# Output projection of a four-layer kernel: a third block prepared ahead of the loop, weight loads asked for earlier, and the first two blocks' reciprocal sums turned on TensorE instead of read from memory

## The chip, the cores and the metric

The kernel runs on one core of one Trainium2 chip. The metric is the device time of one execution in microseconds (us), lower is better; the number reported is the median of several runs.

## The reference, cut to what matters

The program computes two transformer blocks of two layers each, 1024 tokens wide in the model dimension (`DM`). Each of the four layers ends in the same stage: the outputs of its heads ("mixed") are multiplied by a gate through silu, projected by `w_out`, added to the residual and normalised.

```python
# first block, each layer (the last layer keeps the 1024 latent tokens only, 8 blocks of 128; the first has 1280, 10 blocks)
y_l = jnp.concatenate([yr_l * jax.nn.silu(rg_l), ya_l * jax.nn.silu(ag_l), yn_l * jax.nn.silu(ng_l)], axis=-1) @ w_out
x = _layer_norm(DEEPNORM_ALPHA * x + gate[:, None] * y_l, ln_g, ln_b)

# second block, each layer (1024 tokens, 8 blocks)
mixed = jnp.concatenate([_merge(out_fox), _merge(out_sb), _merge(out_mla), _merge(out_mem)], axis=-1)
y = jnp.einsum('bsc,cd->bsd', mixed * jax.nn.silu(gate), w_out[l])
h_res = _layer_norm_2(DEEPNORM_ALPHA_2 * h_res + y, ln_g[l], ln_b[l])
```

The softmax of the attention heads is not divided by its sums when the heads are computed. The reciprocals of the sums are kept, and the output stage multiplies by them: one number per head and token.

## The kernel before

`mixed_out` (L2860) is the output stage. It is called four times; the text below calls the calls stage A (first block, first layer, 10 blocks of 128 tokens), B (first block, second layer, 8 blocks), C and D (second block, both layers, 8 blocks each). A and B have `ncm = 3`: the first three of the eight 128-row parts of the mixed rows come finished from another stage ("ready" rows, scratch `YG`), the other five need the reciprocal sums. C and D have `ncm = 0`: the ready rows are parts 2 and 3, the other six need the sums, and all eight go through the gate. All products are done in two-part precision: each operand is rounded (`mo_wh`, `mo_yh`) and the rest kept (`mo_wl`, `mo_yl`), and three matmuls add up one product, so a block of tokens is 8 parts x 2 halves x 3 = 48 matmuls of 128x512.

The five engines run their own written-out orders and meet at counters. Per block `t` of 128 tokens:

- The DMA queue of SyncE (SP) brings the gate rows (`gates_of`), the head rows (`rows_of`, from scratch `YCM`) and the reciprocal sums, spread over 64 partitions each by a broadcasting read of scratch `RCP` (`sums_of`, L2928, two DMAs), for A and B also the ready rows (`grown`). All of these are two buffers deep. `row` (L2935) brings the residual rows `mo_x`, also two deep.
- ScalarE (ACT): `tanh` of the gate (L2984), `upper` rounds the gated rows (L3006), `norm` applies the layer norm's scale and offset (L3011), `store` sends the result of the block before.
- GpSimd (POOL): `divided` multiplies the head rows by the reciprocal sums (L3063), `power` makes the inverse square root (L3083, L3085), `lower` takes the rest after rounding (L3078), `shift` adds the norm's offset vector (L3090).
- VectorE (DVE): `opened` finishes silu (L3154), `gated` multiplies gate and rows into `mo_yT` (L3174), `summed` reads the product from PSUM, adds the residual and makes the statistics (A and B: L3186, L3188; C and D: L3188 alone; then L3191 to L3197), `scaled` multiplies by the norm's vector (L3203). `split` takes the rest of a weight part (L3211); there are eight.
- TensorE (PE): `first_two` runs blocks 0 and 1 together, part by part as the weights arrive, then `product(t)` from block 2 on (L3116 to L3118).

What the prediction turns on is the queue of loads and the loop. `load(t)` on SP, word for word, and the loop on DVE:

```python
def load(t):                                   # SP, t = 2 .. nblk - 1, one after the other
    u = t % 2
    sp.wait_ge(yt.sem, yt.nth(t - 1))          # gated(t - 2) is done
    gates_of(t, y_in.on(u))
    rows_of(yt_in[:, u], t, 0, nt, y_in.on(u))
    sums_of(t, y_in.on(u))
    ...
    sp.wait_ge(z_ok.sem, z_ok.nth(t - 1))      # summed(t - 2) has made its sum
    row(t)
...
for t in range(nblk):                          # DVE; ACT: tanh, upper, norm, store; POOL: divided, power, lower, shift
    summed(t)
    if t + 2 < nblk:
        gated(t + 2)
    scaled(t)
```

`y_in` counts up when gate rows, head rows and sums have all landed; `tanh(t)` and `divided(t)` wait for it, `gated(t)` waits for both of these. `z_ok` is given by the residual add of `summed` (L3188). So SP issues the loads of block t + 1 right behind `row(t)`, that is when `summed(t - 2)` has given `z_ok`. For blocks 0 and 1 the loads are issued in a separate order ahead of the loop (`late_in`, `ready_in`, `gate_in`), and the same queue carries weight chunks 2 and 3 (each two parts, 1 MB), the residual rows 0 and 1, and the norm's vectors between these and `load(2)`.

Chunks 0 and 1 of the weights are loaded before the stage, by the attention stage's SP queue: `inputs.weights.load` stands in front of the stores of groups `NG - 4` and `NG - 3` (L2645), and waits until the last head has been split (`lo`), because the chunks land in the region of the heads' inputs. The attention stage ends by making the reciprocals (`an_rcp`, L2825), turning them on TensorE and storing them to scratch `RCP` (L2655).

## Time and profile before

| | before |
|---|---|
| median of 3 runs | 4597.92 us |
| lowest and highest | 4594.42 and 4603.12 us |
| profiled execution, its own time | 4608.81 us |
| profiled execution, span of the trace | 4607.0 us |
| granted TensorE clock, mean over the span | 0.932 of full speed |
| PE busy over the span | 3973.1 us (86%) |
| DVE busy over the span | 2697.5 us (59%) |
| POOL busy over the span | 1584.5 us (34%) |
| ACT busy over the span | 1533.3 us (33%) |
| stage A, about 1386 to 1536 us: PE, DVE, POOL busy | 120.0, 99.9, 82.0 of 150 us |
| stage B, about 2821 to 2945 us | 97.2, 81.3, 65.0 of 124 us |
| stage C, about 3669 to 3797 us | 98.1, 72.6, 68.6 of 128 us |
| stage D, about 4481 to 4607 us | 98.0, 73.1, 68.6 of 126 us |

The span is the profiled core's time from its first instruction to its last; the execution's own time has 1.8 us more around it. Busy shares over the span mix many stages with different limits. The four output stages are 528 us of the 4607, so a row of one of them has to be read inside its own window. "Idle before" in a row of the timeline is the time in which that engine did nothing just before the instruction, with what ended the wait.

### The profile page before, as it was taken

What the parts mean: (1) busy time and instruction counts of PE and PEld (TensorE: products, weight loads), DVE (VectorE), ACT (ScalarE), POOL (GpSimd) and SP (SyncE); (2) the same over time, 40 slices, a digit from 0 to 9 for tenths busy, and PEclk for the clock granted to TensorE, in tenths of its full rate; (3) what the DMA queues carried; (4) which work ended last, traced back from release to release, by engine and by line L of the source; (5) the groups of instructions that cost most, each with busy time, mean ns of one, the idle gap of its engine ahead of it and who ended that gap; (6) DMA issues with size and microseconds to landing.
All of it is one profiled execution on the core that took longest, in us unless ns stands there. A gap on an engine that the chain in (4) does not pass through costs nothing. (4 is left out here: it accounts for less than half of the span.)

```text
span 4607.0 us, 105344 instructions
## 1 busy us (share of the span) xinstructions
PE 3973.1 (86%) x44004; PEld 3107.6 (67%) x44004; DVE 2697.5 (59%) x4502; ACT 1533.3 (33%) x2727; POOL 1584.5 (34%) x1276
## 2 busy tenths in 40 slices
PE   6999788877998699978885998689879888987888
PEld 4878688855666587758884676578635667863566
DVE  3466355555666547545555665765576656557665
ACT  1233233324552123323332653210155621014562
POOL 2233144412015423314442112665242255523315
PEclk8999899988999899989997999789988989998998
DMA  5445533352236454553224244533412464341246
GB/s 190 159 169 187 172 88 85 85 204 53 58 92 198 145 162 174 207 163 77 77 74 155 48 99 132 191 101 109 142 42 62 113 179 129 111 138 55 60 106 181
DMA packets 572614, 572.36 MB, mean 124 GB/s; under 512 B 150728, under 2 KB 470364, under 8 KB 570132
## 3 DMA queue, kind: packets, MB, share of 16 engines
q1 hardware_dynamic: 444628, 488.21, 35.2%
q10 hardware_dynamic: 127616, 78.95, 6.0%
q8 instruction: 264, 4.33, 0.4%
q14 instruction: 106, 0.87, 0.1%
HBM read 378.80 MB, written 192.42 MB: 124 GB/s over the span
## 5 line engine op out<-in xcount | busy, mean ns | idle before, releaser
L1096 PE MATMUL pr_acc<-hH,pr_wh 128*128 128x512 f32 (+1 forms) x1288 | 482.9, 375 | 0.0
L1097 PE MATMUL pr_acc<-hL,pr_wh 128*128 128x512 f32 (+1 forms) x1288 | 466.6, 362 | 0.0
L1098 PE MATMUL pr_acc<-hH,pr_wl 128*128 128x512 f32 (+1 forms) x1288 | 466.2, 362 | 0.0
L2753 ACT ACTIVATE an_p<-an_p,an_stat 128x1280 f32<-128x1280 f32 (+5 forms) x372 | 339.6, 914 | 136.8 <-DVE an_stat L2810 133.6
L2706 PE MATMUL an_t<-ident,an_p 128*128 128x128 f32 x2152 | 314.0, 282 | 35.9 <-ACT an_pT L2760 23.2
L2487 POOL TENSOR_TENSOR an_kl<-mo_w,an_kh 128x1280 fp32r<-128x1280 f32 (+3 forms) x36 | 79.3, 2202 | 760.2 <-DVE an_qh L2477 760.0
L2806 DVE CUSTOM_DVE_ANT_0 an_p<-an_s,an_mask 128x256 f32<-128x256 f32 (+8 forms) x308 | 275.0, 893 | 101.3 <-PE an_s L2689 64.4
L1465 POOL TENSOR_TENSOR sp_sl<-sp_w,sp_sh 128x512 fp32r<-128x512 f32 x172 | 246.0, 1437 | 196.6 <-DVE sp_sh L1540 178.2
L2706 PEld LDWEIGHTS an_t<-ident,an_p 128*128 128x128 f32 x2152 | 237.6, 142 | 110.0 <-ACT an_pT L2760 45.9
L2004 DVE TENSOR_TENSOR rk_tu<-rk_tu,rk_ps 128x512 f32<-128x512 f32 x300 | 189.3, 682 | 199.3 <-PE rk_ps L1828 199.3
L1140 POOL TENSOR_TENSOR pr_wl<-pr_w,pr_wh 128x1024 fp32r<-128x1024 f32 x58 | 143.3, 2471 | 469.0 <-DVE pr_wh L1160 469.0
L2065 POOL TENSOR_TENSOR rk_ml<-rk_g,rk_lmask 128x256 f32<-128x256 f32 x300 | 210.8, 728 | 268.6 <-PE rk_ps L1814 267.3
L2734 PE MATMUL an_oacc<-an_pT,an_v 128*64 128x256 f32 (+1 forms) x2352 | 294.4, 374 | 5.1 <-ACT an_pT L2760 2.2
L1374 PE MATMUL sp_acc<-sp_ch,sp_sh 128*128 128x512 f32 x728 | 285.4, 392 | 7.6 <-POOL sp_sl L1465 7.6
L1096 PEld LDWEIGHTS pr_acc<-hH,pr_wh 128*128 128x128 f32 x1288 | 246.0, 191 | 57.9 <-issue 20.5
L1375 PE MATMUL sp_acc<-sp_cl,sp_sh 128*128 128x512 f32 x728 | 285.0, 392 | 0.0
L1376 PE MATMUL sp_acc<-sp_ch,sp_sl 128*128 128x512 f32 x728 | 284.8, 391 | 0.0
L3116 PE MATMUL mo_ps<-mo_wh,mo_yh 128*128 128x512 f32 x544 | 224.9, 414 | 64.9 <-POOL mo_yl L3078 29.9
L1097 PEld LDWEIGHTS pr_acc<-hL,pr_wh 128*128 128x128 f32 x1288 | 245.8, 191 | 38.0 <-issue 1.0
L1098 PEld LDWEIGHTS pr_acc<-hH,pr_wl 128*128 128x128 f32 x1288 | 245.3, 190 | 38.0
L2817 DVE COPY an_pT<-an_t 128x512 f32<-128x512 f32 (+3 forms) x272 | 165.8, 618 | 176.1 <-PE an_t L2706 173.8
L2760 ACT COPY an_pT<-an_t 128x512 f32<-128x512 f32 (+3 forms) x340 | 177.5, 539 | 240.5 <-PE an_t L2706 239.0
(378 smaller groups left out, 9774.7 us busy)
## 6 DMA issues: line engine op xcount, KB each, us to landing
CHK<-ri_out SPq DMA_DIRECT2D x24, 1920.0 KB, 8.0
rk_in<-CHK SPq DMA_DIRECT2D x240, 128.0 KB, 2.5
pr_w<-in_w_in ACTq DMA_DIRECT2D x58, 512.0 KB, 4.3
UT<-pr_out SPq DMA_DIRECT2D x45, 640.0 KB, 4.5
sp_w<-in_w_in ACTq DMA_DIRECT2D x50, 512.0 KB, 5.3
U<-sp_c SPq DMA_DIRECT2D x100, 256.0 KB, 2.0
mod_w<-in_w_mod SPq DMA_DIRECT2D x16, 1024.0 KB, 8.0
mo_w<-in_w_out SPq DMA_DIRECT2D x16, 1024.0 KB, 8.2
```

The source lines that it names most:

```text
L1096: nc.tensor.matmul(out, wh[:, u, k, 0:m], hi, start=(k == 0), stop=False)
L1097: nc.tensor.matmul(out, wh[:, u, k, 0:m], lo, start=False, stop=False)
L1098: ins = nc.tensor.matmul(out, wl[:, u, k, 0:m], hi, start=False, stop=(k == KT - 1))
L1374: nc.tensor.matmul(to, sH[:, a, k, :], cH[:, i, k, :], start=(k == 0), stop=False)
L1375: nc.tensor.matmul(to, sH[:, a, k, :], cL[:, i, k, :], start=False, stop=False)
L1376: ins = nc.tensor.matmul(to, sL[:, a, k, :], cH[:, i, k, :], start=False, stop=(k == H - 1))
L1465: g.tensor_tensor(sL[:, slot(q, i)], weight(q, i), sH[:, slot(q, i)], ALU.subtract).then_inc(w_lo.sem, 1)
L2706: ins = nc.tensor.transpose(bank[:, j * P:(j + 1) * P], Pm[:, n % NPM, j, col:col + P], ident[:])
L2734: ins = nc.tensor.matmul(to, V[:, c % 2, blocks[n][k], :], by_query(PT[:, buffer(n, k), :], a)[:, part, :], start=(k == 0), stop=(k == len ...
L2753: nc.scalar.activation(row, row, ACT.Exp, bias=stat[:, n % NPM, j, 1:2], scale=heads[groups[n][0]].scale, accum_out=total[:, sum_column(n, ...
L2806: V_.tensor_tensor_reduce(out=Pm[:, n % NPM, j, 0:width], in0=scores_at(m, width), in1=extra, scale=1.0, scalar=-3.0e38, op0=ALU.add, op1= ...
L3116: nc.tensor.matmul(bank(t, n), YH[:, y, k, :], WH[:, k, cols], start=begin, stop=False)
```

## The change

Five things are changed, in all four output stages and in the attention stage that runs before each.

1. In the attention stage the loads of weight chunks 0 and 1 stand in front of the stores of groups `NG - 6` and `NG - 5` instead of `NG - 4` and `NG - 3`. The wait for the last head's split stays in front of them.
2. Blocks 0 and 1 no longer read their sums from `RCP`. DVE copies the reciprocals, which the attention stage left in SBUF, into a wide tile with each number repeated 64 times (`mo_wide_sums`), TensorE turns the tile into two PSUM banks that blocks 2 and 3 use later, and `gate_normed` on DVE multiplies the opened gate by them. POOL's `divided(0)` and `divided(1)` and four broadcasting DMAs go. The eight warm-up matmuls at the stage's start go too.
3. The `mo_yl` of the ready rows of blocks 0 and 1 (`lower_ready`) is made on DVE instead of POOL.
4. Block 2 is prepared ahead of the loop: `tanh(2)` stands between weight casts on ACT, `gated(2)` on DVE between the split of chunk 2 and the split of chunk 3.
5. The loop prepares block `t + 3` in round `t` instead of block `t + 2`, on ACT, POOL and DVE. On ACT `norm(t)` now stands in front of `upper(t + 3)`. `load(t)` on SP is as before, and so are its waits.

```diff
@@ attention, SP
-                    if kind == "store" and x in (NG - 4, NG - 3):
+                    if kind == "store" and x in (NG - 6, NG - 5):
...
-                        inputs.weights.load(sp, x - NG + 4)
+                        inputs.weights.load(sp, x - NG + 6)
@@ mixed_out, SP, ahead of the loop
...
                         rows_of(yt_in[:, t, a - ncm:b - ncm], t, a - ncm, b - ncm, late_in[t].sem)
-                    sums_of(t, late_in[t].sem)
@@ mixed_out, ACT
                 rounded(2, 1)
+                tanh(2)
                 rounded(3, 0)
+                upper(2)
                 rounded(3, 1)
                 for t in range(nblk):
-                    if t + 2 < nblk:
-                        tanh(t + 2)
-                        upper(t + 2)
+                    if t + NY < nblk:
+                        tanh(t + NY)
                     norm(t)
+                    if t + NY < nblk:
+                        upper(t + NY)
                     if t:
                         store(t - 1)
@@ mixed_out, POOL
-                lower_ready(0)
-                lower_ready(1)
-                divided(0)
                 lower_later(0)
-                divided(1)
                 lower_later(1)
+                divided(2)
+                lower(2)
                 pool.wait_ge(cst.sem, cst.after(1))
                 for t in range(nblk):
-                    if t + 2 < nblk:
-                        divided(t + 2)
+                    if t + NY < nblk:
+                        divided(t + NY)
                     power(t)
-                    if t + 2 < nblk:
-                        lower(t + 2)
+                    if t + NY < nblk:
+                        lower(t + NY)
                     if t + 1 < nblk:
                         shift(t)
@@ mixed_out, TensorE
-                warm(core, ps[:, 3072:3328], 4)
+                for t in range(2):
+                    pe.wait_ge(wd.sem, wd.nth(t + 1))
+                    for i in range(nsum):
+                        two = wide[:, t, 2 * i:2 * i + 2, :].rearrange("p h d -> p (h d)")
+                        ins = nc.tensor.transpose(spread(t)[:, i * P:(i + 1) * P], two, core.ident[:])
+                    ins.then_inc(bc.sem, 1)
                 first_two()
@@ mixed_out, DVE
+                def lower_ready(t):
+                    dve.wait_ge(yr_hi.sem, yr_hi.nth(t + 1))
+                    V.tensor_tensor(YL[:, t, first], YT[:, t, first], YH[:, t, first], ALU.subtract).then_inc(yr_lo.sem, 1)
+
+                def gate_normed(t):
+
+                    dve.wait_ge(bc.sem, bc.nth(t + 1))
+                    for i in range(len(later)):
+                        rows, sums = summed_part(i)
+                        spread_i = spread(t)[:, sums.start * P:sums.stop * P].rearrange("p (k t) -> p k t", t=P)
+                        ins = V.tensor_tensor(gt[:, t, rows], gt[:, t, rows], spread_i, ALU.mult)
+                    ins.then_inc(gn.sem, 1)
+                    dve.wait_ge(gn.sem, gn.nth(t + 1))
...
+                for t in range(2):
+                    V.tensor_copy(wide[:, t], heads_rcp[:, :, t:t + 1].to_broadcast([P, 2 * nsum, HD])).then_inc(wd.sem, 1)
                 split(0, 0)
...
-                for i in (2, 3):
-                    for j in range(2):
-                        split(i, j)
+                split(2, 0)
+                split(2, 1)
+                gated(2)
+                split(3, 0)
+                split(3, 1)
                 dve.wait_ge(cst.sem, cst.after(1))
                 for t in range(nblk):
                     summed(t)
-                    if t + 2 < nblk:
-                        gated(t + 2)
+                    if t + NY < nblk:
+                        gated(t + NY)
                     scaled(t)
```

`NY` is 3. The instructions stand as follows in stage A. DVE, from the split of chunk 1's second part to the first statistics of the loop, before (`mo_wl` is a weight part's rest, `mo_gate` the opened gate, `mo_yT` the gated rows, `mo_z` the sum):

```order
L3211 TENSOR_TENSOR mo_wl<-mo_w,mo_wh 128x1024
L3154 SCALAR_TENSOR_TENSOR mo_gate<-mo_tanh,mo_gate 128x640
L3165 SCALAR_TENSOR_TENSOR mo_yT<-mo_gate,mo_ycm 128x640
L3211 TENSOR_TENSOR mo_wl<-mo_w,mo_wh 128x1024 x4
L3186 TENSOR_TENSOR mo_z<-mo_ps,mo_vecs 128x1024
L3188 SCALAR_TENSOR_TENSOR mo_z<-mo_x,mo_z 128x1024
L3191 BN_STATS mo_small<-mo_z 128x6 x2
```

and now:

```order
L3231 TENSOR_TENSOR mo_wl<-mo_w,mo_wh 128x1024
L3185 SCALAR_TENSOR_TENSOR mo_yT<-mo_gate,mo_ycm 128x640
L3231 TENSOR_TENSOR mo_wl<-mo_w,mo_wh 128x1024 x2
L3160 SCALAR_TENSOR_TENSOR mo_gate<-mo_tanh,mo_gate 128x640
L3194 SCALAR_TENSOR_TENSOR mo_yT<-mo_gate,mo_ycm 128x640
L3231 TENSOR_TENSOR mo_wl<-mo_w,mo_wh 128x1024 x2
L3206 TENSOR_TENSOR mo_z<-mo_ps,mo_vecs 128x1024
L3208 SCALAR_TENSOR_TENSOR mo_z<-mo_x,mo_z 128x1024
L3211 BN_STATS mo_small<-mo_z 128x6 x2
```

The last two splits moved behind one pair of gate and row operations, that of block 2, which stood after the first sum before; the splits now wait for what that pair waits for.

ACT, from the cast of block 1's late rows to the second round of the loop, before (`mo_wh` and `mo_yh` are casts of weights and gated rows, `mo_z` the norm):

```order
L2996 CAST mo_yh<-mo_yT 128x640
L3020 CAST mo_wh<-mo_w 128x1024 x3
L2984 ACTIVATE mo_tanh<-mo_gate 128x640
L3006 CAST mo_yh<-mo_yT 128x1024
L3011 ACTIVATE mo_z<-mo_z,mo_small 128x1024
L2984 ACTIVATE mo_tanh<-mo_gate 128x640
L3006 CAST mo_yh<-mo_yT 128x1024
L3011 ACTIVATE mo_z<-mo_z,mo_small 128x1024
L3015 DMA XA<-mo_z 128x1024
```

and now:

```order
L3003 CAST mo_yh<-mo_yT 128x640
L3027 CAST mo_wh<-mo_w 128x1024
L2991 ACTIVATE mo_tanh<-mo_gate 128x640
L3027 CAST mo_wh<-mo_w 128x1024
L3013 CAST mo_yh<-mo_yT 128x1024
L3027 CAST mo_wh<-mo_w 128x1024
L2991 ACTIVATE mo_tanh<-mo_gate 128x640
L3018 ACTIVATE mo_z<-mo_z,mo_small 128x1024
L3013 CAST mo_yh<-mo_yT 128x1024
```

The tanh and the cast of block 2 moved up between the weight casts, the tanh that opens the loop is now that of block 3, and in each round the norm moved ahead of the cast.

SP, from the late rows of block 0 to the first residual rows, before (`mo_rcp` is the spread of the sums):

```order
L2922 DMA mo_ycm<-YCM 128x5x128
L2928 DMA mo_rcp<-RCP 64x5x128 x2
L2917 DMA mo_gate<-UT 128x3x128
L2917 DMA mo_gate<-UT 128x2x128
L2922 DMA mo_ycm<-YCM 128x5x128
L2928 DMA mo_rcp<-RCP 64x5x128 x2
L2407 DMA mo_w<-in_w_out 128x2x1024 x2
L2935 DMA mo_x<-in_XC 128x1024 x2
```

and now:

```order
L2930 DMA mo_ycm<-YCM 128x5x128
L2925 DMA mo_gate<-UT 128x3x128
L2925 DMA mo_gate<-UT 128x2x128
L2930 DMA mo_ycm<-YCM 128x5x128
L2407 DMA mo_w<-in_w_out 128x2x1024 x2
L2943 DMA mo_x<-in_XC 128x1024 x2
```

Four DMAs of the sums left this piece. The gate of block 1 and the weights moved up by them; everything from the first `load` on stands in the same order as before.

## Rows read from the trace of the kernel before

**Rows 1.** One line's group: L3191, first and last start, stages A, B, C, D.

```profile
L3191 DVE BATCH_NORM_STATS2 mo_small<-mo_z x20: 675/686/696, 1423.4 to 1526.1; 128x6 f32<-128x512 f32 x20
...
L3191 DVE BATCH_NORM_STATS2 mo_small<-mo_z x16: 676/686/696, 2856.6 to 2936.0; 128x6 f32<-128x512 f32 x16
...
L3191 DVE BATCH_NORM_STATS2 mo_small<-mo_z x16: 675/686/695, 3710.1 to 3788.0; 128x6 f32<-128x512 f32 x16
...
L3191 DVE BATCH_NORM_STATS2 mo_small<-mo_z x16: 674/686/698, 4519.6 to 4598.0; 128x6 f32<-128x512 f32 x16
```

**Rows 2.** Timeline of PE, stage A: start us, duration, instruction, idle before.

```profile
1409.50 0.63 PE L3118 MATMUL mo_ps<-mo_wh,mo_yl 128*128 128x512 f32 x1
1409.93 0.63 PE L3116 MATMUL mo_ps<-mo_wh,mo_yh 128*128 128x512 f32 x1
...
1422.88 0.39 PE L3117 MATMUL mo_ps<-mo_wl,mo_yh 128*128 128x512 f32 x1
1423.11 0.39 PE L3118 MATMUL mo_ps<-mo_wh,mo_yl 128*128 128x512 f32 x1
1430.35 0.80 PE L3116 MATMUL mo_ps<-mo_wh,mo_yh 128*128 128x512 f32 x1 [6.86 <-POOL mo_yl L3078]
```

**Rows 3.** Timeline of SP's queue, stage A: one round's residual rows.

```profile
1458.19 0.35 SPq L2935 DMA_DIRECT2D mo_x<-in_XC  x1
```

**Rows 4.** Timeline of ACT, stage A, one round.

```profile
1466.66 0.74 ACT L2984 ACTIVATE mo_tanh<-mo_gate 128x640 f32<-128x640 f32 x1 [2.87 <-DMA mo_rcp<-RCP]
1473.23 1.05 ACT L3006 CAST mo_yh<-mo_yT 128x1024 fp32r<-128x1024 f32 x1 [5.82 <-DVE mo_yT L3174]
...
1474.18 1.24 ACT L3011 ACTIVATE mo_z<-mo_z,mo_small 128x1024 f32<-128x1024 f32 x1
```

**Rows 5.** Timeline of POOL, stage A, the same round.

```profile
1468.65 2.57 POOL L3063 TENSOR_TENSOR mo_ycm<-mo_ycm,mo_rcp 128x640 f32<-128x640 f32 x1
1471.68 1.06 POOL L3083 TENSOR_TENSOR mo_small<-mo_small,minus_half 128x1 f32<-128x1 f32 x1 [0.46 <-DVE mo_small L3197]
1472.82 0.42 POOL L3085 TENSOR_TENSOR mo_small<-mo_small 128x1 f32<-128x1 f32 x1
1474.36 2.38 POOL L3078 TENSOR_TENSOR mo_yl<-mo_yT,mo_yh 128x1024 fp32r<-128x1024 f32 x1 [1.11 <-ACT mo_yh L3006]
1477.90 2.40 POOL L3090 TENSOR_TENSOR mo_z<-mo_z,mo_vecs 128x1024 f32<-128x1024 f32 x1 [1.16 <-DVE mo_z L3203]
```

**Rows 6.** Timeline of DVE, stage A: the same round, then the last blocks.

```profile
1472.37 0.82 DVE L3174 SCALAR_TENSOR_TENSOR mo_yT<-mo_gate,mo_ycm 128x640 f32<-128x640 f32 x1
1475.45 2.37 DVE L3203 TENSOR_TENSOR mo_z<-mo_z,mo_vecs 128x1024 f32<-128x1024 f32 x1 [2.26 <-ACT mo_z L3011]
1477.75 1.21 DVE L3186 TENSOR_TENSOR mo_z<-mo_ps,mo_vecs 128x1024 f32<-128x1024 f32 x1
1478.99 2.40 DVE L3188 SCALAR_TENSOR_TENSOR mo_z<-mo_x,mo_z 128x1024 f32<-128x1024 f32 x1
...
1516.22 1.29 DVE L3191 BATCH_NORM_STATS2 mo_small<-mo_z 128x6 f32<-128x512 f32 x2
...
1520.21 1.22 DVE L3203 TENSOR_TENSOR mo_z<-mo_z,mo_vecs 128x1024 f32<-128x1024 f32 x1 [2.21 <-ACT mo_z L3011]
```

**Rows 7.** Timelines of SP and ACT, stage C: a round's residual rows, its tanh.

```profile
3731.90 0.34 SPq L2935 DMA_DIRECT2D mo_x<-HA  x1
...
3741.29 1.06 ACT L2984 ACTIVATE mo_tanh<-mo_gate 128x1024 f32<-128x1024 f32 x1 [2.08 <-DMA mo_rcp<-RCP]
```

**Rows 8.** Timeline of ACT, stage A: the tanh of block 2.

```profile
1417.97 0.74 ACT L2984 ACTIVATE mo_tanh<-mo_gate 128x640 f32<-128x640 f32 x1 [8.48 <-DMA mo_rcp<-RCP]
```

**Rows 9.** Stage A, 3 us by engine; last PEclk, DMA share, GB/s.

```profile
1405.00:1408.00 3.00, 0.39 (x1) 0.00 (x0) 2.33 (x3) 2.07 (x3) 1.27 (x1) 0.50 1.04 418
```

**Rows 10.** Timelines of SP and POOL, end of the attention before stage C.

```profile
3642.69 13.49 SPq L2653 DMA_DIRECT2D YCM<-an_oT  x6
...
3644.34 2.38 POOL L2494 TENSOR_TENSOR an_qh<-mo_w,an_qh 64x1024 fp32r<-64x1024 f32 x1
```

More of the change, by code:

```diff
@@ L2400, in __init__ @@
         self.OT = core.sb(s, "an_oT", [P, NOUT, 2 * P])
-        self.rcpT = core.sb(s, "an_rcpT", [sums, P])
+        self.rcp, self.rcpT = core.sb(s, "an_rcp", [P, sums]), core.sb(s, "an_rcpT", [sums, P])
         self.loaded = [core.move(f"mo_w_loaded{c}") for c in range(self.CHUNKS)]
@@ L2557, in attention @@
         rank = [sum(other.row < head.row for other in heads) for head in heads]
-        total, rcp = core.sb(s, "an_sum", [P, NT]), core.sb(s, "an_rcp", [P, NT])
+        total, rcp = core.sb(s, "an_sum", [P, NT]), inputs.weights.rcp
         mask = core.sb(s, "an_mask", [P, TT + P])
@@ L2873, in mixed_out @@
     ready_in = [core.move(f"mo_ready_in{t}") for t in range(2)]
-    late_in = [core.move(f"mo_late_in{t}", len(later) + 2) for t in range(2)]
+    late_in = [core.move(f"mo_late_in{t}", len(later)) for t in range(2)]
     y_in, x_in, yg_in = core.landing("mo_y_loaded", per=3 + len(gates)), core.landing("mo_x_loaded"), core.landing("mo_yg_loaded")
@@ L2886, in mixed_out @@
     y_hi, y_lo = core.counter("mo_y_rounded"), core.counter("mo_y_split")
+    bc, gn = core.counter("mo_sums_spread"), core.counter("mo_gate_normed")
+    wd = core.counter("mo_sums_wide")
     with ExitStack() as s:
@@ L2902, in mixed_out, with spread @@
         first = slice(*ready)
+        wide = core.sb(s, "mo_wide_sums", [P, 2, 2 * nsum, HD])
+        heads_rcp = weights.rcp[:].rearrange("p (h t) -> p h t", h=2 * nsum)
+        def spread(t):
+            return ps[:, (2 + t) * 1024:(2 + t) * 1024 + nsum * P]
         def summed_part(i):
@@ L3056, in divided @@
                     u = t % 2
-                    if t < 2:
-                        pool.wait_ge(late_in[t].sem, late_in[t].after(1))
-                    else:
-                        pool.wait_ge(y_in.on(u), y_in.step(t - 2, u))
+                    pool.wait_ge(y_in.on(u), y_in.step(t - 2, u))
                     for i in range(len(later)):
@@ L3064, in divided @@
                     ins.then_inc(yn.sem, 1)
-                def lower_ready(t):
-                    pool.wait_ge(yr_hi.sem, yr_hi.nth(t + 1))
-                    nc.gpsimd.tensor_tensor(YL[:, t, first], YT[:, t, first], YH[:, t, first], ALU.subtract).then_inc(yr_lo.sem, 1)
                 def lower_later(t):
@@ L3161, in gated_later @@
                 def gated_later(t):
-                    dve.wait_ge(yn.sem, yn.nth(t + 1))
+                    dve.wait_ge(late_in[t].sem, late_in[t].after(1))
                     for i, (a, b) in enumerate(later):
@@ L3172, in gated @@
                     dve.wait_ge(yr_lo.sem, yr_lo.nth(2))
-                    dve.wait_ge(yn.sem, yn.nth(t + 1))
+                    dve.wait_ge(yn.sem, yn.nth(t - 1))
                     V.scalar_tensor_tensor(YT[:, u, ncm:NK, :], gt[:, u], 0.5, yt_in[:, u], ALU.mult, ALU.mult).then_inc(yt.sem, 1)
@@ L3211, in split @@
                     V.tensor_tensor(WL[:, 2 * c + j, :], W[:, c, j], WH[:, 2 * c + j, :], ALU.subtract).then_inc(w_lo.sem, 1)
+                for t in range(2):
+                    V.tensor_copy(wide[:, t], heads_rcp[:, :, t:t + 1].to_broadcast([P, 2 * nsum, HD])).then_inc(wd.sem, 1)
                 split(0, 0)
-                split(0, 1)
                 if ncm:
+                    lower_ready(0)
+                    split(0, 1)
+                    lower_ready(1)
+                    opened(0)
+                    gate_normed(0)
                     split(1, 0)
-                    opened(0)
                     gated_later(0)
+                    opened(1)
+                    gate_normed(1)
                     split(1, 1)
-                    opened(1)
                     gated_later(1)
                 else:
+                    split(0, 1)
                     opened(0)
                     gated_ready(0)
+                    gate_normed(0)
+                    lower_ready(0)
                     opened(1)
                     gated_ready(1)
+                    gate_normed(1)
+                    lower_ready(1)
+                    gated_later(0)
                     split(1, 0)
-                    gated_later(0)
                     split(1, 1)
                     gated_later(1)
-                for i in (2, 3):
-                    for j in range(2):
-                        split(i, j)
+                split(2, 0)
[3 more added lines that the diff above has]
+                split(3, 1)
                 dve.wait_ge(cst.sem, cst.after(1))
@@ L3235, in _ @@
                     summed(t)
-                    if t + 2 < nblk:
-                        gated(t + 2)
+                    if t + NY < nblk:
+                        gated(t + NY)
                     scaled(t)
     spent([(x, 1) for x in w_in + gate_in + ready_in + late_in] + [(w_hi, NK), (w_lo, NK), (cst, 1), (chain, (NS // 2 + 2) * nblk)]
-          + [(y_in, nblk - 2), (x_in, nblk)] + [(yg_in, nblk - 2 if ncm else 0), (yr, 0 if ncm else 2), (yr_hi, 2), (yr_lo, 2)]
+          + [(y_in, nblk - 2), (x_in, nblk)] + [(yg_in, nblk - 2 if ncm else 0), (yr, 0 if ncm else 2), (yr_hi, 2), (yr_lo, 2), (bc, 2), (gn, 2), (wd, 2), (yn, nblk - 2)]
           + [(stored[u], (nblk + NZ - 1 - u) // NZ) for u in range(NZ)]
-          + [(x, nblk) for x in (y_hi, y_lo, th, gm, yn, yt, mm, z_ok, st, pw, nb, nrm, sc, fin)])
+          + [(x, nblk) for x in (y_hi, y_lo, th, gm, yt, mm, z_ok, st, pw, nb, nrm, sc, fin)])
 def first_heads(core, last):
```

## The prediction

> **What bounds the kernel now.** I read the busy table by stage first, then one line's group over each of the four output stages, then one round of the loop engine by engine. A measurement of this kernel can tell about 0.2% (9 us) from no change. The first view says that PE is busy 77 to 80% of an output stage, so neither PE nor any other engine is simply full. Line L3191 starts right behind a block's sum. Its first and last start [rows 1], less 0.65 us (the last start is the second of a pair), give the time from the first block's sum to the last one's: 102.0 us in A, 78.8 in B, 77.3 in C, 77.8 in D.
>
> In that time a round costs 11.6 us in A, against 48 matmuls 0.23 us apart = 11.0 us on PE [rows 2]. The little that is over is a chain: gated rows on DVE, cast on ACT (1.05), norm on ACT (1.24) [rows 4], so that DVE stands idle for 2.26 us before it may scale [rows 6]. The loads do not bound a round now, and this is what to look at. SP issues the residual rows at 1458.19 [rows 3], when a sum is made, and the loads of the next block but two right behind them. They land at 1466.66, when tanh starts [rows 4]: **8.5 us after the sum**. In C it is 3731.90 to 3741.29, 9.4 us [rows 7]. The product of gate and rows that needs them runs at 1472.37 [rows 6], a round later, so 8.5 us are hidden behind other work.
>
> The second thing to see is the start of a stage. Block 2's loads land at 1417.97, after ACT has idled 8.48 us [rows 8], and PE idles 6.86 us before block 2 [rows 2] and then runs at the lower clock (0.43 us from matmul to matmul, 1.2 GHz) for some nine of them: 9 x 0.2 = 1.8 us more. This gap is what the change goes for.
>
> **The change, part by part.**
>
> *The loop, one block further ahead.* load(t + 3) on SP stands behind row(t + 2), and that waits for the sum of round t. Before, round t prepared block t + 2, whose loads had been issued a round earlier. Now round t prepares block t + 3, whose loads are issued when that same round has just made its sum. DVE stands in its queue at the product of gate and rows, with the scaling of this round and the sum of the next behind it; ACT stands in tanh, with norm(t) behind it; POOL stands in the multiply by the sums, with power(t) behind it. So one round is now a closed loop that goes through memory. From the sum of round t at 0, in A and B: loads landed 8.5 [rows 3, 4]; POOL multiplies by the sums, 2.57 beside a busy DVE [rows 5], less with DVE idle for most of it, I take 2.1: 10.6; power 1.06 + 0.42 with the steps between them, 1.6 [rows 5]: 12.2; norm 1.24 [rows 4]: 13.5; scale, 1.22 with POOL idle [rows 6]: 14.8; the next sum's first half 1.21: 16.0; its second half 2.40, since POOL is at its subtraction (2.38) and shift (2.40) then [rows 5, 6]: **18.4 us**. DVE's own work on the gate (0.8 + 0.82) runs beside POOL's and ends before it matters. In C and D: loads 9.4 [rows 7], the multiply is six parts instead of five, 2.6, power about 2.0 in two wider steps, norm 1.24, scale 1.22, the sum one instruction of 1.22, with 0.3 for steps between: **18.0 us**. These hold for all rounds that prepare a block: 7 in A, 5 each in B, C and D, 22 in all.
>
> The ends of the stages. In A and B the last two sums come at DVE's own pace: from 1516.22 to the end of the scaling at 1521.43 are 5.2 us, then 1.21 and 2.40 [rows 6], 8.9 a block. A: 7 x 18.4 + 2 x 8.9 = 146.6, against 102.0, **+44.6**. B: 5 x 18.4 + 17.8 = 109.8 against 78.8, **+31.0**. In C and D the last product decides: four rounds 72.0, its low half ready 18.8 after the fifth sum (norm ends at 15.3, cast 1.05, subtraction 2.38), product 11.0 + 1.8 at the lower clock, sum 1.2: 104.8 against 77.3 and 77.8, **+27.5** and **+27.0**. Together **+130 us**. The norm ahead of the cast is counted in this: it would save DVE one cast, 1.05 us, in a round that the old chain bounds, and here takes it off the way to the next sum.
>
> *Block 2 ahead of the loop.* Its product of gate and rows now stands in front of the split of weight chunk 3 on DVE. Block 2's loads come last in a full queue (DMA share above 1 and 418 GB/s [rows 9]). Four DMAs of the sums are gone from it, 0.64 MB: 1.6 us earlier at 418 GB/s, and more with their short packets, up to 4; I take 3 for A and B and about 4 for C and D. So they land at 1415.0 in A; tanh 0.74, opening 0.8, product 0.82, with the multiply on POOL beside it: 1417.6; split 1.22: 1418.9. Only then may PE go on with parts 6 and 7 of block 0: 12 matmuls at the lower clock 5.2, sum 2.4: 1426.5, against 1423.4 before [rows 1]. **+3 us** in A and in B, about 0 in C and D, **+6** in all. The gap before block 2 becomes a gap before part 6, and the first sum, which opens the closed loop, is no earlier.
>
> *Sums through TensorE, ready rows' subtraction on DVE, no warm-up.* DVE gets two copies (640 or 768 wide), two or more multiplies and two subtractions per stage, each near 0.8 [rows 6], some 4 to 5 us; PE gets 10 or 12 transposes and loses eight matmuls; POOL loses six instructions. All of that ends before block 2's loads land, which ends the prologue: ACT now idles 8.48 us before them [rows 8]. I count 0. If that cover went, it would cost up to 5 us a stage; the earlier rows of blocks 0 and 1 could give back as much, but block 2 stops that.
>
> *Weights asked for sooner.* Chunks 0 and 1 feed work that is followed by an idle PE anyway: no gain. The cost: SP waits for the last head's split with the stores of groups NG - 6 and later behind it. In front of C, that split ends at 3646.72, while SP issues six stores from 3642.69 to 3656.18 [rows 10], so the wait is under 4.1 us, with four output buffers as cover. I take 0, and 0 to 4 a stage for the range.
>
> Sum: 130 + 6 = 136 us. The profiled execution took 4608.8, so it would take 4745; on the median of 4597.9 that is **4734 us**, slower by 3%.
>
> **The rule on the shared port.** Beside each other, DVE's half sum takes 2.40 and the scaling 2.37, alone 1.22 [rows 6]. DVE starts at 1478.99, POOL's shift ends at 1480.30, DVE ends 1.09 later [rows 5, 6]. The Trainium skill, "SBUF — State Buffer", section "SBUF: two separate sides", says that VectorE and GpSimd share one pair of ports as an exclusive lock, held for a whole instruction, and the later one blocks fully. By that rule, the trace agrees, no smooth sharing; a round would come out at either end below.
>
> **Rivals.**
>
> *Slower still: the lock is lost twice.* The second half sum meets POOL's subtraction and, if POOL goes first again, its shift as well: 16.0 in the round, POOL busy from 14.6 to 17.0 and on to 19.4, then 1.1: 20.4 instead of 18.4. For it: two POOL instructions stand back to back there. Against: DVE waits already when the second would start. 12 rounds x 2 = 24 more: 4758. Chance 0.12.
>
> *The loads land sooner than in the rows,* because they no longer run beside a round's other traffic. 512 KB of residual rows and 3 x 320 KB are 1.5 MB, 3.5 us at 418 GB/s [rows 9], the floor; halfway, 6 us, the round is 16 and 22 x 2.6 = 57 us less: 4677. Against: in the rows the queue was nearly free too. Chance 0.06. The Trainium skill, "DMA: Bandwidth & Descriptors", section "Anatomy of one DMA — SWDGE (gpsimd) path", gives about 2.0 us plus bytes over 436e3 per us. By that, an estimate of 5.4 us for the 1.5 MB, and a total of about 4665; the 8.5 us measured speak against it.
>
> *Faster, as meant.* If the loads of block t + 3 were there when round t wants them, PE would be the bound: no gap before block 2 (6.86 + 1.8, four stages: 35 us) and rounds of 11.0 instead of 11.6 (22 x 0.6 = 13): 4550. It needs a landing within 1.7 us of the sum (18.4 - 8.5 = 9.9 us is the rest of the round, 11.6 the old one), where the nearest row has 8.5. It remains only if I misread SP's order, or if something lets the loads go before the sum. Chance 0.05.
>
> *No effect in sum,* a small exposure that the prologue pays: it would take rounds within 0.5 us of the old ones, 0.02.
>
> **How the numbers follow.** Forecast 4734, chance 0.75. Per round I trust the sum to -1.7 (power and multiply at their shortest, a half sum undisturbed) and +1.5: 22 rounds are -37 and +33; the prologue adds -6 to +8. So 4695 to 4775 holds the forecast nearly whole and the lock rival; left out are the sooner landing, faster and the small exposure, 0.13. Faster by over 0.2%: 0.05. Within: 0.02. Slower: 0.93.
>
> **What would show it.** Right: L3208's sums 18 us apart in all four stages; in front of tanh a wait on the sums' DMA of about 7 us in every round; DVE idle some 9 us in front of its products and scalings; PE idle 5 to 7 us before each block from block 3 on, restarting at the lower clock; block 0's parts 6 and 7 waiting for a split that stands behind block 2's product. Wrong: rounds under 13 us; tanh of block t + 3 starting less than 4 us after the sum; or an attention stage that got longer, which would make the early weights the cause.

## The result and the profile after

| | before | after |
|---|---|---|
| median | 4596.17 us | 4724.4 us |
| lowest and highest | 4588.75 and 4603.12 us | 4722.23 and 4728.67 us |
| span of the profiled execution | 4607.0 us | 4720.1 us |
| granted TensorE clock, mean | 0.932 | 0.927 |

The changed kernel is slower: ratio 1.0277, interval 1.0263 to 1.0290, 128 us on the medians, where 136 was forecast. The spans are only 113 us apart: the profiled execution of before took 4608.8 us, 12.6 above the median and more than any run in the table, and that of after lies 2.2 us below its median. The stages alone differ by 125.6 us, as the next table shows, so outside them the profiled execution of after is 12.5 us shorter. No run tells what makes that difference; it is as large as the 12.6 us.

One line's group over the four stages, first and last start of the statistics, answers to [rows 1]:

```profile
L3211 DVE BATCH_NORM_STATS2 mo_small<-mo_z x20: 675/686/696, 1421.1 to 1564.2; 128x6 f32<-128x512 f32 x20
...
L3211 DVE BATCH_NORM_STATS2 mo_small<-mo_z x16: 676/686/697, 2892.4 to 2996.7; 128x6 f32<-128x512 f32 x16
...
L3211 DVE BATCH_NORM_STATS2 mo_small<-mo_z x16: 675/685/696, 3766.3 to 3872.2; 128x6 f32<-128x512 f32 x16
...
L3211 DVE BATCH_NORM_STATS2 mo_small<-mo_z x16: 675/686/695, 4605.3 to 4711.1; 128x6 f32<-128x512 f32 x16
```

Less 0.65 us as in the prediction, a stage takes 142.5, 103.6, 105.2 and 105.2 us from its first sum to its last. In the tables below "first" is the time from a stage's start (its first weight cast) to the first statistics, "loop" that from the first sum to the last, both in us.

| | A first, loop | B | C | D | sum first | sum loop |
|---|---|---|---|---|---|---|
| before | 36.6, 102.0 | 34.9, 78.8 | 40.4, 77.3 | 38.2, 77.7 | 150.1 | 335.8 |
| after | 38.9, 142.5 | 36.8, 103.6 | 41.4, 105.2 | 37.9, 105.2 | 155.0 | 456.5 |

So the loops hold +120.7 us and the starts +4.9: 125.6, beside 128 on the medians. Now one round in stage A, engine by engine. SP's queue, one round's residual rows, the first loads behind them, and the residual rows of the next round (answers to [rows 3]):

```profile
1457.03 0.35 SPq L2943 DMA_DIRECT2D mo_x<-in_XC  x1
1457.43 0.96 SPq L2925 DMA_DIRECT2D mo_gate<-UT  x2
...
1475.49 0.35 SPq L2943 DMA_DIRECT2D mo_x<-in_XC  x1
```

ACT, the same round (answers to [rows 4]):

```profile
1466.44 0.74 ACT L2991 ACTIVATE mo_tanh<-mo_gate 128x640 f32<-128x640 f32 x1 [13.04 <-DMA mo_rcp<-RCP]
1469.68 1.24 ACT L3018 ACTIVATE mo_z<-mo_z,mo_small 128x1024 f32<-128x1024 f32 x1 [2.50 <-POOL mo_small L3088]
```

POOL, the same round (answers to [rows 5]):

```profile
1466.49 1.56 POOL L3070 TENSOR_TENSOR mo_ycm<-mo_ycm,mo_rcp 128x640 f32<-128x640 f32 x1 [7.25 <-DMA mo_rcp<-RCP]
1468.01 1.13 POOL L3086 TENSOR_TENSOR mo_small<-mo_small,minus_half 128x1 f32<-128x1 f32 x1
1469.22 0.43 POOL L3088 TENSOR_TENSOR mo_small<-mo_small 128x1 f32<-128x1 f32 x1
1471.93 2.44 POOL L3081 TENSOR_TENSOR mo_yl<-mo_yT,mo_yh 128x1024 fp32r<-128x1024 f32 x1 [2.29 <-ACT mo_yh L3013]
1474.34 3.35 POOL L3093 TENSOR_TENSOR mo_z<-mo_z,mo_vecs 128x1024 f32<-128x1024 f32 x1
```

DVE, from the end of one sum to the next (answers to [rows 6]):

```profile
1454.89 2.12 DVE L3208 SCALAR_TENSOR_TENSOR mo_z<-mo_x,mo_z 128x1024 f32<-128x1024 f32 x1
...
1467.21 1.52 DVE L3160 SCALAR_TENSOR_TENSOR mo_gate<-mo_tanh,mo_gate 128x640 f32<-128x640 f32 x1 [8.40 <-ACT mo_tanh L2991]
1468.77 0.83 DVE L3194 SCALAR_TENSOR_TENSOR mo_yT<-mo_gate,mo_ycm 128x640 f32<-128x640 f32 x1
1470.95 1.23 DVE L3223 TENSOR_TENSOR mo_z<-mo_z,mo_vecs 128x1024 f32<-128x1024 f32 x1 [1.36 <-ACT mo_z L3018]
1472.10 1.22 DVE L3206 TENSOR_TENSOR mo_z<-mo_ps,mo_vecs 128x1024 f32<-128x1024 f32 x1
1473.35 2.11 DVE L3208 SCALAR_TENSOR_TENSOR mo_z<-mo_x,mo_z 128x1024 f32<-128x1024 f32 x1
```

This is the closed loop of the prediction. The sum ends at 1457.01, SP issues at 1457.03, and all three engines stand until the reciprocal sums of the block three further on have landed at 1466.4. Each has that wait in its own row: 13.04 us on ACT, which had nothing to do from 3.6 us before the sum's end, 7.25 on POOL, 8.40 on DVE through ACT's tanh. Before, POOL and DVE had none there and ACT 2.87. Then come the scaling and the half sums, and the queue is let go again, 18.46 us after the last time.

What PE makes of it, in its timeline of stage A (waits from part 6 of block 0 on; answers to [rows 2]):

```profile
1412.90 0.77 PE L3117 MATMUL mo_ps<-mo_wh,mo_yh 128*128 128x512 f32 x1 [6.68 <-DVE mo_wl L3231]
...
1416.28 0.79 PE L3117 MATMUL mo_ps<-mo_wh,mo_yh 128*128 128x512 f32 x1 [0.48 <-DVE mo_wl L3231]
...
1437.75 0.80 PE L3117 MATMUL mo_ps<-mo_wh,mo_yh 128*128 128x512 f32 x1 [5.68 <-POOL mo_yl L3081]
...
1456.07 0.76 PE L3117 MATMUL mo_ps<-mo_wh,mo_yh 128*128 128x512 f32 x1 [5.50 <-POOL mo_yl L3081]
```

The 6.86 us in front of block 2 are gone. There are 6.68 us in front of part 6 of block 0 instead, waiting for a weight split, and 3.8 to 6.5 in front of each block that a round prepares. DVE's timeline names what stood before that split:

```profile
1409.26 1.50 DVE L3160 SCALAR_TENSOR_TENSOR mo_gate<-mo_tanh,mo_gate 128x640 f32<-128x640 f32 x1 [9.16 <-ACT mo_tanh L2991]
1410.79 0.82 DVE L3194 SCALAR_TENSOR_TENSOR mo_yT<-mo_gate,mo_ycm 128x640 f32<-128x640 f32 x1
1411.53 1.22 DVE L3231 TENSOR_TENSOR mo_wl<-mo_w,mo_wh 128x1024 fp32r<-128x1024 f32 x1
```

The row of this line in the profile's costliest groups sums it up. PE's idle time in front of these matmuls was 64.9 us before:

```profile
L3116 PE MATMUL mo_ps<-mo_wh,mo_yh 128*128 128x512 f32 x544 | 224.9, 414 | 64.9 <-POOL mo_yl L3078 29.9
```

and is 146.9 us now:

```profile
L3117 PE MATMUL mo_ps<-mo_wh,mo_yh 128*128 128x512 f32 x544 | 240.8, 443 | 146.9 <-POOL mo_yl L3081 109.3
```

### The profile page after: what moved, and what is told of

It reads as the page before. It is cut to its first block and busy times, and to the rows that moved or that the text cites. A ratio compares the mean times of both kernels' runs of the same rounds, so it can differ in the third digit from the quotient of the medians.

```text
span 4720.1 us, 105368 instructions
## 1 busy us (share of the span) xinstructions
PE 3995.7 (85%) x44016; PEld 3119.5 (66%) x44016; DVE 2707.3 (57%) x4530; ACT 1533.3 (32%) x2727; POOL 1558.8 (33%) x1256
## 3 DMA queue, kind: packets, MB, share of 16 engines
q1 hardware_dynamic: 438740, 485.33, 33.8%
## 5 line engine op out<-in xcount | busy, mean ns | idle before, releaser
L3117 PE MATMUL mo_ps<-mo_wh,mo_yh 128*128 128x512 f32 x544 | 240.8, 443 | 146.9 <-POOL mo_yl L3081 109.3
```

Of the source, the lines that this page charges most:

```text
L3117: nc.tensor.matmul(bank(t, n), YH[:, y, k, :], WH[:, k, cols], start=begin, stop=False)
```

## The experiments

The theory: the loop is slow because load(t + 3) is issued behind the sum of round t, which is the round that needs it. Nothing else in the change costs more than a few us. The rivals: the distance of three itself, the norm ahead of the cast, the sums through TensorE, the early weights. Edits are against the changed kernel unless said.

**1. The loads let go before the sum.** Everything of the change stays; SP issues a block's loads ahead of the wait for the sum.

```diff
                         grown(t, yg_in.on(u))
-                    sp.wait_ge(z_ok.sem, z_ok.nth(t - 1))
-                    row(t)
...
+                load(2)
                 for t in range(2, nblk):
-                    load(t)
+                    if t + 1 < nblk:
+                        load(t + 1)
+                    sp.wait_ge(z_ok.sem, z_ok.nth(t - 1))
+                    row(t)
```

> The changed kernel with one thing moved on SP: the loads of block t + 1 (gate rows, head rows, sums, ready rows) are issued in front of the wait for the sum of block t - 2 and the residual rows of block t, not behind it. Nothing else differs. Theory (a round is closed through memory, because the loads leave only when the round's own sum is made): the loads leave a round earlier, tanh no longer waits on the sums' DMA, PE bounds the rounds at about 11.0 us. From first to last sum about 93 us in A and 70 to 72 in B, C, D, where the changed kernel has 142.5, 103.6, 105.2, 105.1; the first sums stay some 5 us late in all. Total about 4571 us, between 4560 and 4590. Rival (the order of work on DVE, ACT and POOL makes the round long, not the loads): over 4690.

Measured: 4570.8 us, ratio 0.9950 (0.9932 to 0.9969). The order of a few lines on one queue is worth some 150 us (0.9950 against 1.0277). The loops are 95.2, 72.3, 68.4, 68.3. A round in stage A on ACT and on PE:

```profile
1452.87 0.74 ACT L2993 ACTIVATE mo_tanh<-mo_gate 128x640 f32<-128x640 f32 x1 [1.11 <-DMA mo_rcp<-RCP]
1460.85 1.25 ACT L3020 ACTIVATE mo_z<-mo_z,mo_small 128x1024 f32<-128x1024 f32 x1 [7.24 <-POOL mo_small L3090]
```

```profile
1414.74 0.77 PE L3119 MATMUL mo_ps<-mo_wh,mo_yh 128*128 128x512 f32 x1 [7.74 <-DVE mo_wl L3233]
...
1418.13 0.80 PE L3119 MATMUL mo_ps<-mo_wh,mo_yh 128*128 128x512 f32 x1 [0.48 <-DVE mo_wl L3233]
```

These two are PE's last waits of the stage; from block 2 on PE never waits in any of the four stages, most rounds are 11.25 us long in A and B and 11.5 in C and D, and the distance of three does what it was made for. The order of SP's queue is the cause. What is left is the wait for the split, 7.74 us, and the first sums are the latest of all kernels: 40.5, 36.9, 42.1, 39.4.

**2. The loads still behind the sum, but ahead of the residual rows.** `row(t)` goes behind `load(t + 1)`, both behind the wait for `z_ok`.

```diff
-                    sp.wait_ge(z_ok.sem, z_ok.nth(t - 1))
-                    row(t)
...
+                load(2)
                 for t in range(2, nblk):
-                    load(t)
+                    sp.wait_ge(z_ok.sem, z_ok.nth(t - 1))
+                    if t + 1 < nblk:
+                        load(t + 1)
+                    row(t)
```

> The changed kernel with SP's order inside a round turned: behind the wait for the sum come first the loads of block t + 1 and then the 512 KB of residual rows of block t, which are needed a round later. Theory: the loads land sooner by the residual rows' issue (0.4 us) and by what their data holds up on the DMA engines (512 KB at 418 GB/s, 1.2 us), about 1.5 us in each of 22 rounds, so about 33 us less: 4691, between 4675 and 4705. Rival (the landing is not what closes the round): 4724 within noise. A second rival (only the issue time counts, the data flow beside each other): 22 x 0.4 = 9 us less, 4715.

Measured: 4695.6 us, ratio 1.0222 (1.0205 to 1.0240). SP and ACT in stage A:

```profile
1453.46 0.89 SPq L2925 DMA_DIRECT2D mo_gate<-UT  x2
...
1456.85 0.49 SPq L2943 DMA_DIRECT2D mo_x<-in_XC  x1
```

```profile
1460.89 0.74 ACT L2993 ACTIVATE mo_tanh<-mo_gate 128x640 f32<-128x640 f32 x1 [11.07 <-DMA mo_rcp<-RCP]
```

In this round the landing took 7.4 us instead of 9.4, but the changed kernel's round shown above is its slowest in A. On the mean the loads land 7.6 to 8.8 us after the sum, in the changed kernel 8.1 to 9.9, so 0.5 to 1.1 us sooner; the loops are 435.7 us in sum instead of 456.5, 0.95 us a round. The theory had 1.5 a round and its second rival 0.4: the truth lies between. The 512 KB of residual rows in front explain a small part of the landing only; most of it stays with the loads themselves.

**3. The loop's distance back to two**, block 2 still prepared ahead, the norm behind the cast again.

```diff
                     summed(t)
-                    if t + NY < nblk:
-                        gated(t + NY)
+                    if 0 < t < nblk - 2:
+                        gated(t + 2)
...
```

The same is done to ACT's tanh and cast and to POOL's multiply and subtraction.

> The changed kernel with the loop's distance set back: round t prepares block t + 2 (round 0 none, since block 2 is prepared ahead of the loop), with ACT's tanh and cast ahead of the norm as before. Early weights, sums through TensorE and block 2 ahead of the last weight splits stay. Theory: the rounds return to 11.6 us, tanh is hidden again; the gap of PE before block 2 is gone, but block 3 is prepared only in round 1, so PE waits about 2 to 3 us for it. About 4 us less per stage, 5 more for the late first sums: about 4585, between 4575 and 4600. Rival (sums through TensorE or the early weights cost in the loop or in the attention stage): over 4600.

Measured: 4588.3 us, ratio 0.9996 (0.9985 to 1.0007). The loops are those of before or a little less (99.5, 76.1, 77.6, 76.5), the first sums later than before in sum (154.5 against 150.1). The whole loss was in the distance, as long as the loads stay behind the sum. The norm's place went back with it; experiment 7 tries that part by itself. The rest of the change nets to nothing.

**4. The sums through TensorE, the early weights, no warm-up, alone.** Experiment 3 with `tanh(2)`, `divided(2)`, `lower(2)`, `upper(2)` and `gated(2)` back in the loop's round 0.

```diff
-                divided(2)
-                lower(2)
...
                 split(2, 1)
-                gated(2)
                 split(3, 0)
```

> The kernel before with two parts of the change: weights asked for sooner, and blocks 0 and 1's sums through TensorE (with the subtraction of the ready rows on DVE and without warm-up). Block 2 and the loop are as before. Theory (these parts cost nothing and shorten the start): PE's gaps inside the first two blocks (3.4 and 3.1 us in A, 3.7 in B, 1.0 and 3.0 in C) shrink, first sums 3 to 7 us earlier in each stage, about 18 us less in all: 4578, between 4568 and 4590. Rival (covered by something else, the stage is paced by block 2's loads): 4596 within noise.

Measured: 4571.7 us, ratio 0.9948 (0.9930 to 0.9965). Against before the loops are the same (102.1, 78.8, 77.3, 77.3), and the first sums come 6.9, 5.9, 6.5 and 5.3 us sooner: 24.6 us, the whole gain. PE's waits in front of a product in stage A:

```profile
1397.14 0.50 PE L3112 MATMUL mo_ps<-mo_wh,mo_yh 128*128 128x512 f32 x1 [0.95 <-POOL mo_yl L3073]
...
1416.55 0.80 PE L3112 MATMUL mo_ps<-mo_wh,mo_yh 128*128 128x512 f32 x1 [6.86 <-POOL mo_yl L3078]
```

The wait before block 2 is the old 6.86 us to the hundredth. But it is reached sooner. In the kernel before PE had two waits for the late rows of blocks 0 and 1:

```profile
1402.92 0.50 PE L3116 MATMUL mo_ps<-mo_wh,mo_yh 128*128 128x512 f32 x1 [3.37 <-POOL mo_yl L3073]
...
1408.48 0.79 PE L3116 MATMUL mo_ps<-mo_wh,mo_yh 128*128 128x512 f32 x1 [3.09 <-POOL mo_yl L3073]
```

Now there is one of 0.95, and block 2's loads land 26.5 us after the stage's start, not 31.2. I had counted this part at nothing.

**5. Block 2's preparation behind all weight splits and casts**, loop as in the change.

```diff
-                tanh(2)
                 rounded(3, 0)
-                upper(2)
                 rounded(3, 1)
+                tanh(2)
+                upper(2)
...
-                gated(2)
                 split(3, 0)
                 split(3, 1)
+                gated(2)
```

> The changed kernel with only block 2's preparation moved behind all weight casts and splits; loads and loop as changed. Theory: first sums 6 to 9 us earlier per stage, the closed rounds unchanged at 17 to 18 us; from the first sum on nothing can catch up, so the gain comes out whole: 4724 - 28 = 4696, between 4688 and 4706. Rival (the closed rounds hide an earlier first sum): 4715 to 4724.

Measured: 4690.2 us, ratio 1.0222 (1.0200 to 1.0243), so 0.55% or some 25 us below the changed kernel; 34 us on the medians, of two chips. The first sums are 34.8, 32.6, 33.8, 32.7: 21 us less where the theory had 28, and that is the price of a split that waits behind a load it doesn't need. So the theory was wrong where it said that nothing else in the change costs more than a few us.

**6. Both mends together**, the edits of 1 and 5.

> The kernel with the loads a round ahead (as in e_loads_ahead) and, besides, block 2's tanh, cast and product of gate and rows moved behind all weight casts and splits, still ahead of the loop. Theory (the first sum is late in e_loads_ahead because the splits of weight chunk 3 stand behind block 2's product and so behind its loads): first sums about 30 us after the stage's start as in e_sums_only (29.7, 29.0, 33.9, 32.9) instead of 40.5, 36.9, 42.1, 39.4, the rounds as in e_loads_ahead, about 1 us of a gap before block 2. Per stage 6 to 9 us less than e_loads_ahead: about 4542, between 4532 and 4555. Rival (block 2's preparation holds the first sum anyway, since summed(0) stands behind it on DVE): 4560 to 4571.

Measured: 4549.3 us, ratio 0.9910 (0.9885 to 0.9935), and on another chip, run again under the name of experiment 10, 4540.6 us, ratio 0.9900 (0.9883 to 0.9917). It beats both kernels, the one before by 0.9 to 1.0%. First sums 36.4, 30.8, 34.3, 33.3 (134.8 in sum), loops 95.0, 74.1, 70.7, 70.5 (310.3): against before 15.3 and 25.5 us less, 41 together, where the ratios say 41 and 46. The theory had first sums as early as in experiment 4, and in C and D they nearly are; in A they come at 36.4 us instead of 29.7, since the first sum still stands behind block 2's product on DVE. So its rival was right in part.

**7. The norm ahead of the cast, alone.** Experiment 4 with the order of ACT's queue of the change.

```diff
                     if t + 2 < nblk:
                         tanh(t + 2)
-                        upper(t + 2)
                     norm(t)
+                    if t + 2 < nblk:
+                        upper(t + 2)
```

> e_sums_only with ACT's norm(t) in front of the cast of block t + 2, nothing else. Theory: DVE's idle time before the scaling falls from 2.26 to about 1.2 us, but the cast and the low half of block t + 2 come 1.2 us later, and with only two blocks in flight PE then waits for them: a pair of rounds is at least 8.2 (low half ready after the sum) + 11.0 (product) + 3.7 (sum) = 22.9 us in A and B, 11.45 a round instead of 11.6, and near 11.0 instead of 11.4 in C and D. About 6 us less than e_sums_only: 4566, between 4558 and 4572. Rival (the idle time goes whole, 1 us in each of 22 rounds down to PE's 11.0): 4555. Rival (the later low half costs more than it gives): over 4573.

Measured: 4577.0 us, ratio 0.9970 (0.9956 to 0.9984), no gain: its loops are 104.8, 81.5, 80.3, 79.3, each 2 to 3 us longer than in experiment 4. DVE in stage A:

```profile
1453.86 1.23 DVE L3219 TENSOR_TENSOR mo_z<-mo_z,mo_vecs 128x1024 f32<-128x1024 f32 x1 [1.36 <-ACT mo_z L3018]
1457.04 1.23 DVE L3202 TENSOR_TENSOR mo_z<-mo_ps,mo_vecs 128x1024 f32<-128x1024 f32 x1 [1.96 <-PE mo_ps L3115]
```

The wait for the norm fell from 2.26 to 1.36 us, and the time came back at once as a wait of 1.96 us for the product, which starts later because its low half now stands behind the norm. A round in the middle of A is 11.68 us long instead of 11.61. The rest of the loss is at the two ends: PE waits 8.38 us instead of 6.86 before block 2, and the last round is 10.45 us instead of 9.23. The theory of a small gain fell; the rival held.

**8. The early weights taken back**, in the kernel of experiment 4.

```diff
-                    if kind == "store" and x in (NG - 6, NG - 5):
+                    if kind == "store" and x in (NG - 4, NG - 3):
```

> e_sums_only with the weight loads back in front of the stores of groups NG - 4 and NG - 3. Theory (chunks 0 and 1 were in time in the kernel before, no cast waited for them): no difference, 4572 within 5 us. Rival (the early weights carry part of what e_sums_only gains): 4577 to 4590.

Measured: 4557.9 us, ratio 0.9938 (0.9919 to 0.9957). The interval overlaps that of experiment 4 (0.9930 to 0.9965), but the medians of two chips are 14 us apart, so the question went to one chip:

**9. The early weights taken back** in the kernel of experiment 6, by the same edit, and **10.** its partner, experiment 6 unchanged.

> The same kernel with the loads of weight chunks 0 and 1 back in front of the stores of groups NG - 4 and NG - 3. Theory (the early weights are worth nothing, since the stage is set by block 2's landing): within 5 us of its partner. Rival (they cost time, as the median of 4558 against 4572 of two different chips hints: the stores behind the wait are late and the stage after them too): 8 to 14 us below its partner, 4538 or so.

> The order of loads ahead with block 2's preparation behind the weights, once more as it was, as the partner on this chip of the next kernel and of the one before. Both theories: 4549, ratio 0.991.

Measured: 4543.1 us and 0.9897 (0.9881 to 0.9914) with late weights, 4540.6 us and 0.9900 (0.9883 to 0.9917) with early ones. The same: the early weights neither pay nor cost more than this measurement can tell, some 0.2%.

**11. Block 3's loads held until block 2's have landed**, in the kernel of experiment 6, because PE still waits before block 2 and the two blocks' loads share the queue.

```diff
                 for t in range(2, nblk):
+                    if t == 2:
+                        sp.wait_ge(y_in.on(0), y_in.step(0, 0))
                     if t + 1 < nblk:
                         load(t + 1)
```

> The order of loads ahead with block 2's preparation behind the weights, and one wait more on the load queue: the loads of block 3 are held until those of block 2 have landed. Theory (block 2's landing sets PE's wait before block 2, 6.00 us in stage A, and block 3's loads share the queue with it: its tanh comes 28.7 us after the stage's start with them, 26.3 without): the landing is 2.4 us sooner in A, and 0 to 2.4 in the others, at most 10 us together, so 4541 beside 4549, and PE's wait in A near 3.6 us. Rival (the loads of block 3 then come too late for the second round and give it back): 4549 or more, and a wait on a DMA in front of block 3's tanh.

Measured: 4542.1 us, ratio 0.9898 (0.9881 to 0.9914), the same as its partner. PE before block 2 in stage A, first of the partner, then of this kernel, and this kernel's tanh of blocks 2 and 3:

```profile
1411.91 0.79 PE L3119 MATMUL mo_ps<-mo_wh,mo_yh 128*128 128x512 f32 x1 [5.66 <-POOL mo_yl L3083]
```

```profile
1413.35 0.50 PE L3121 MATMUL mo_ps<-mo_wh,mo_yh 128*128 128x512 f32 x1 [3.91 <-POOL mo_yl L3085]
```

```profile
1406.64 0.74 ACT L2995 ACTIVATE mo_tanh<-mo_gate 128x640 f32<-128x640 f32 x1 [8.75 <-DMA mo_rcp<-RCP]
1413.48 0.74 ACT L2995 ACTIVATE mo_tanh<-mo_gate 128x640 f32<-128x640 f32 x1 [2.60 <-DMA mo_rcp<-RCP]
```

The mechanism is there: the landing is 1.7 us sooner after the stage's start and PE's wait as much shorter. Block 3's tanh now waits 2.60 us for its loads where the partner's waits 0.49, as the rival had it, but nothing is lost by that. The output stages are 5.5 us shorter in sum (first sums 134.2 instead of 138.4, loops 306.3 instead of 307.6). The 5.5 us do not show in the time: a measurement of this kernel is not that fine.

## Why the prediction was right, and where it was not

**The closed loop: right.** Set against the round above, from the end of one sum to the end of the next:

| ends after the sum, us | forecast | measured |
|---|---|---|
| loads landed | 8.5 | 9.4 |
| multiply by the sums | 10.6 | 11.0 |
| power | 12.2 | 12.6 |
| norm | 13.5 | 13.9 |
| scaling | 14.8 | 15.2 |
| half sum | 16.0 | 16.3 |
| second half sum | 18.4 | 18.45 |

Experiment 1 shows it by the release of the loads alone, and experiment 3 by the distance, with the norm's place. One of its signs was off: in front of tanh the wait was to be about 7 us, and it is 10.7 to 16.7, since ACT has nothing to do from before the sum ends. PE's waits before a block are 3.8 to 6.5 us, not 5 to 7.

**The size of a round: 0.6 us too long in A, 1.2 in B.** The mean round is 17.8 us in A, 17.2 in B, 18.0 in C and 17.8 in D, against 18.4, 18.4, 18.0 and 18.0. The round in the table has a slow landing; the means of the landings are 8.7, 8.1, 9.9 and 9.6 us. In A and B two terms were too large: the multiply takes 1.56 us with DVE idle, not 2.1, and the second half sum 2.11, not 2.40, since POOL's subtraction started 1.4 us ahead of it. So the loops of A and B came out 4.1 and 6.2 us under the forecast, and those of C and D about 0.4 over: 120.7 for 130. In D that is luck in part: its first four rounds take 70.2 us instead of the 72.0 forecast, and from there to the last sum it is 35.0 instead of 32.8: the low half came 19.9 us after the fifth sum instead of 18.8, and product and sum took 15.2 instead of 14.0, at a mean granted clock of 0.80.

**The landing.** I took it from [rows 3, 4] though it was off the critical path there, and it held when it came onto it: the rival that it would be 6 us found nothing. Experiment 2 shows one thing that shortens it, by 0.5 to 1.1 us. The Trainium skill, "DMA: Bandwidth & Descriptors", section "Anatomy of one DMA — SWDGE (gpsimd) path", states its sum for one DMA on the GpSimd path; for all the bytes of a round it led to an estimate of 5.4 us. The measured 8.1 to 9.9 us speak against using it for the five or six DMAs that SyncE's queue issues before the reciprocal sums have landed.

**Block 2 ahead of the loop: the net came out (+4.9 for +6), by luck, as the parts in it were wrong and cancelled.** The first sums moved by +2.3, +1.9, +1.0 and -0.3 us. I had a loss of 6 us and nothing else. It is a gain of 24.6 (experiment 4), of which the split behind block 2's product takes back 21.1 (155.0 - 133.9, experiment 5), and block 2's product ahead of the first sum another 8.4 (133.9 - 125.5, experiments 5 and 4), nearly all of it in A and B (5.1 and 3.6). The step that failed is "I count 0" for the sums through TensorE, with its reason, that block 2's landing ends the prologue and block 2 stops any gain. Two things were wrong in it. The landing itself moved: 4.9, 4.9, 4.2 and 5.9 us sooner after the stage's start, where I had 3 to 4. And the late rows of blocks 0 and 1 were on the path to the first sum: PE's two waits for them were in the trace of before, and I had read only the one in front of block 2.

**Early weights: 0, right** as far as can be told (experiments 9 and 10). **The norm ahead of the cast** was said to save DVE 1.05 us where the old chain bounds; experiment 7 shows that it saves nothing there.

**The rivals.** The lock lost twice: no. DVE's second half sum takes 2.11 us, loses to POOL's subtraction once and is served before POOL's shift, which takes 3.35 us instead of 2.40 and so pays the rest. "SBUF — State Buffer", section "SBUF: two separate sides", of the Trainium skill says that the later of the two engines blocks until the holder's instruction is over; by that rule, the trace agrees. Faster as meant: 4550 us was near the kernel whose loads leave before the sum and whose splits don't wait, 4549.3 and 4540.6 us, but by other terms. The price was 35 us for the gap before block 2 and 13 for rounds of 11.0 us, all in the loops. Measured are 25.5 us in the loops and 15.3 at the starts; in A PE still waits 5.7 to 6.0 us before block 2, and the rounds are 11.25 us in A and B and 11.5 in C and D.

What stays open: how the gain of experiment 4 divides between the lighter load queue, the sums through TensorE, the subtraction on DVE and the missing warm-up. These were not tried apart. Why a round's loads take 8 to 10 us to land is open too; the residual rows account for about 1 us of it.

## What to carry to other kernels

A preparation that is moved one block ahead needs its loads one block ahead too: follow the load's issue back to the wait in front of it, and see whether that wait is for the round that now consumes it. On an engine that works in order, work that waits for a late load does not belong in front of work that another engine already waits for; here that was 21 us. When a large edit is a mixture, a part that gains can hide behind one that loses; undo each by itself before the whole is dropped.

## What was not expected of the hardware

- The landing of a round's loads is nearly the same off the critical path (means of 9.2, 8.7, 9.6 and 9.7 us in the four stages of the kernel before) and on it (8.7, 8.1, 9.9 and 9.6 us), and with 512 KB fewer in front of it, it is 0.5 to 1.1 us sooner on the mean.
- Where DVE and POOL contend, the loss goes from one to the other by turns. In the kernel of experiment 10 both engines' rows show it, DVE and then POOL:

```profile
1409.52 3.41 DVE L3210 SCALAR_TENSOR_TENSOR mo_z<-mo_x,mo_z 128x1024 f32<-128x1024 f32 x1
```

```profile
1409.51 2.34 POOL L3083 TENSOR_TENSOR mo_yl<-mo_yT,mo_yh 128x1024 fp32r<-128x1024 f32 x1 [2.70 <-ACT mo_yh L3015]
1411.81 2.55 POOL L3072 TENSOR_TENSOR mo_ycm<-mo_ycm,mo_rcp 128x640 f32<-128x640 f32 x1
```

DVE starts 0.01 us behind POOL's subtraction, ends 1.08 us behind its end, and takes 3.41 us for what takes 1.23 alone; POOL's multiply, which takes 1.56 in the closed loop, then stands 1 us.
